# Spreading a norm's factors over the partitions with a transpose in place of a product

### What is the reference?

```python
def rms_norm(x, g):
    xf = x.astype(jnp.float32)
    y = xf * lax.rsqrt(jnp.mean(xf * xf, axis=-1, keepdims=True) + EPS)
    return (y * g.astype(jnp.float32)).astype(x.dtype)
...
# first block, layer l
h_lat = modulate(rms_norm(x_lat, g_mix[l]), sh1, sc1)
...
q = (rms_norm(c_q, p['g_q']) @ p['w_uq'])...
kv = (rms_norm(c_kv, p['g_kv']) @ p['w_ukv'])...
...
o_b = rms_norm(o_b, p['g_sub']) * (1.0 - lam_init)
...
h_lat = modulate(rms_norm(x_lat, g_ffn[l]), sh2, sc2)
x_lat = x_lat + gt2 * conv_ffn(h_lat, p)
...
# second block, layer l
h = rms_norm_2(x, norm1_g)
...
o_b = rms_norm_2(o_b, gla_norm_g).reshape(nbat, S, B_VWIDTH)   # over heads of 64
...
x = x + conv_glu_ffn(rms_norm_2(x, norm2_g), w_up, conv_w, conv_b, w_down)
```

### What was edited?

With one head, the spread of a tile is now one call of the transpose, with the broadcast column as its input and the identity as its other operand; it writes the same place of PSUM. With two heads the product stays. The order of the work, the semaphores and the buffers are the same.

```diff
                 pe.wait_ge(rstd_ready, norms.now())
                 for t in range(count):
-                    j = first + t
+                    j, o = first + t, ps[:, ACC_BANKS + t // QT, (t % QT) * P:(t % QT + 1) * P]
+                    if heads == 1:
+                        mm = nc.tensor.transpose(o, rstd[:, j:j + 1].to_broadcast([P, P]), col("ident", 0, P))
+                        continue
                     for h in range(heads):
                         n = P // heads
-                        mm = nc.tensor.matmul(ps[h * n:(h + 1) * n, ACC_BANKS + t // QT, (t % QT) * P:(t % QT + 1) * P],
+                        mm = nc.tensor.matmul(o[h * n:(h + 1) * n, :],
                                               rstd[:, j * heads + h:j * heads + h + 1].to_broadcast([P, n]),
                                               col("ident", 0, P), start=True, stop=True)
                 mm.then_inc(signal, 1)
```

### What does the profiler show before the change?

The page is one execution under the profiler, slowest core; times in us unless marked ns, Lnnn a source line. Parts: engine busy times, 40 slices in busy tenths (PEclk is TensorE's granted clock), DMA queues, the critical chain, the costliest instruction groups (busy, mean ns, idle before and its releaser), DMA issues.

```text
span 3457.2 us, 45971 instructions
## 1 busy us (share of the span) xinstructions
PE 3363.4 (97%) x18212; PEld 2719.8 (79%) x18212; DVE 2091.0 (60%) x3304; ACT 1318.5 (38%) x2084; POOL 123.0 (4%) x70
## 2 busy tenths in 40 slices
PE   7999999999999999999999999998999999999998
PEld 5866788888888887667787888876888887678887
DVE  5856663455577754555546775596566549756643
ACT  4454453333213323544434333446323334532222
POOL 0000000000000000000000000160000006000000
PEclk9999999999999999999999999999999999999999
DMA  6411111212262232101122333320233332123332
GB/s 261 151 44 44 49 55 68 62 55 67 97 237 97 80 116 67 43 19 43 55 92 86 96 97 108 97 86 32 86 97 95 104 104 85 44 68 97 96 98 97
DMA packets 79221, 300.56 MB, mean 87 GB/s; under 512 B 8784, under 2 KB 8912, under 8 KB 77904
## 3 DMA queue, kind: packets, MB, share of 16 engines
q1 hardware_dynamic: 77760, 291.47, 26.1%
q10 hardware_dynamic: 1296, 6.82, 0.5%
HBM read 296.16 MB, written 2.10 MB: 86 GB/s over the span
## 4 chain that ended last, share of the span: by engine, by line
PE 88%; DVE 7%; ACT 2%; issue 1%; DMA 1%; POOL 0%; SPq 0%; DVEq 0%; ACTq 0%
PE ps L758 24%; PE ps L760 24%; PE ps L759 24%; PE ps L1077 2%; PE ps L1119 2%; PE ps L1143 1%; PE ps L1157 1%; PE ps L1164 1%; PE ps L1134 1%; DVE work L2947 1%; DVE top L2946 1%; PE ps L1020 1%; PE ps L1022 1%; PE ps L1021 1%; PE ps L776 1%
## 5 line engine op out<-in xcount | busy, mean ns | idle before, releaser
L2203 DVE TENSOR_TENSOR split<-raw,split 128x1024 fp32r<-128x1024 f32 x406 | 497.1, 1225 | 767.0 <-ACT split L1597 766.2
L1597 ACT ACTIVATE split<-raw 128x1024 fp32r<-128x1024 f32 x436 | 460.2, 1056 | 732.8 <-PE ps L760 661.3
L758 PE MATMUL ps<-h,split 128*128 128x512 f32 x1320 | 521.6, 395 | 0.0
L760 PE MATMUL ps<-h,split 128*128 128x512 f32 x1320 | 514.1, 389 | 0.0
L759 PE MATMUL ps<-h,split 128*128 128x512 f32 x1320 | 513.9, 389 | 0.0
L758 PE MATMUL ps<-h_hl,split 128*128 128x512 f32 (+1 forms) x752 | 283.8, 377 | 11.9 <-DVE h_hl L2283 8.6
L758 PEld LDWEIGHTS ps<-h,split 128*128 128x128 f32 x1320 | 247.8, 188 | 58.9 <-issue 6.9
L759 PEld LDWEIGHTS ps<-h,split 128*128 128x128 f32 x1320 | 247.9, 188 | 53.7 <-issue 3.3
L760 PEld LDWEIGHTS ps<-h,split 128*128 128x128 f32 x1320 | 247.7, 188 | 52.1
L760 PE MATMUL ps<-h_hl,split 128*128 128x512 f32 (+1 forms) x752 | 265.7, 353 | 0.0
L759 PE MATMUL ps<-h_hl,split 128*128 128x512 f32 (+1 forms) x752 | 265.5, 353 | 0.0
(11 more groups left out here) (441 smaller groups left out, 6349.0 us busy)
## 6 DMA issues: line engine op xcount, KB each, us to landing
raw<-wstream SPq DMA_DIRECT2D x442, 512.0 KB, 3.5
ada_t<-ada_w SPq DMA_DIRECT2D x80, 512.0 KB, 4.6
first_w<-ada_first SPq DMA_DIRECT2D x4, 2048.0 KB, 25.2
x<-x_in SPq DMA_DIRECT2D x1, 3072.0 KB, 13.2
x<-x_in ACTq DMA_DIRECT2D x1, 3072.0 KB, 10.9
ada_c<-c_in SPq DMA_DIRECT2D x2, 1024.0 KB, 5.2
out<-x SPq DMA_DIRECT2D x8, 256.0 KB, 2.0
par<-params SPq DMA_DIRECT2D x1, 1345.0 KB, 6.4
```

Source lines behind the costliest of these rows:

```text
L758: nc.tensor.matmul(o, wh, a[0], start=first, stop=False)
L760: return nc.tensor.matmul(o, wl, a[0], start=False, stop=last)
L1597: nc.scalar.activation(split_of(n)[:, 0, :], raw[:, n % RAW_SLOTS, :], copy).then_inc(hi_split, 1)
L2203: nc.vector.tensor_tensor(split_of(n)[:, 1, :], raw[:, n % RAW_SLOTS, :], split_of(n)[:, 0, :].bitcast(F32), ALU.subtract).then_inc(split_ ...
```

### What were the times without the change?

| | us |
|---|---|
| median of three runs | 3458.23 (3457.04 to 3459.3) |
| profiled execution, own time | 3459.02 |
| span of its trace | 3457.2 |
| TensorE busy (PE) | 3363.4 (97% of the span) |
| TensorE weight load busy (PEld) | 2719.8 (79%) |
| VectorE busy (DVE) | 2091.0 (60%) |
| ScalarE busy (ACT) | 1318.5 (38%) |
| mean granted TensorE clock | 0.991 of full speed |

### Did it help?

About level: a run takes 0.2% less time than it did.

The kernel with the transposes took 3452.7 us (median of 17 runs, 3446.6 to 3457.5) beside 3459.3 us of the kernel before in the same sessions: the ratio is 0.998, with a 95% interval of 0.9973 to 0.9987, or 4.5 to 9.3 us. One of the 17 runs of the kernel before, 3759.9 us, is a slow one and not in the ratio. The change is a gain, and about six tenths of the 11.5 us that were forecast. The profiled execution itself took 3455.2 us with a span of 3453.1 us, 4.1 us shorter than the span before; its mean granted clock was 0.988, where the 17 runs had 0.9906 on average and the kernel before 0.9908 (mean of the 53 runs whose clock is on record), so this one profile understates the change.

What follows compares the result with a forecast made beforehand. The prediction took TensorE to bound the kernel where the change acts. About 98 tiles at 0.107 us gave 10.5 us, the last norm about 1.0 us: 11.5 us saved, so 3447.0 us, between 3442 and 3454.

Steps and rivals of the forecast that it cites:

- the 11.5 us that were forecast: Whole program: 10.5 us from about 98 tiles at the upper clock plus about 1.0 us from the last norm, 0.33%.
- one record and one weight load from each of 108 tiles: One-head spreads: 216 matmul records and as many weight loads, two per product; a transpose is one record; nothing added or moved.
- The price of a tile: In one-head spreads, a product holds TensorE 0.2125 us a tile, a transpose 0.105 us, saving 0.107 us.
- The last norm: Four tiles at the end, 2.07 us as eight records near half speed, should give back about 1.0 us.
- what a spread no longer takes comes off the end almost whole: Spreads stand mid-stream on TensorE's chain, so later products or VectorE's scaling start that much sooner.
- TensorE's 88% of the chain: TensorE's share of the chain of work that ended last, taken to show TensorE bounds where the change acts.
- waits for VectorE that a sooner start doesn't shorten: A smaller loss at the end of some spreads, given no size.
- priced these tiles at the upper clock: About 98 tiles were taken to run at the upper clock, saving 0.107 us each, 10.5 us.
- The first norm: Six tiles in a stage where TensorE also waits for weights to be loaded; nothing counted.
- the strongest way to no gain: Shorter bursts idle TensorE while VectorE scales; granted clock falls, half speed for 24 us costs 12 us, time stays 3458.

### Why the direction was right and the size too large

**The cause of the gain.** The prediction took one record and one weight load from each of 108 tiles. That held: the kernel with the transposes has 108 TensorE records less, and it took 3452.7 us where the kernel before took 3459.3 (ratio 0.998, 0.9973 to 0.9987). With each transpose issued twice it took 3460.5 us, no better than before; with a product in one pass in its place 3452.8 us. So the gain is the second pass of the float32 product, a record and a weight load a tile; that the record left is a transpose adds nothing that these medians show.

**The price of a tile.** Forecast were 0.2125 us for a product, 0.105 us for a transpose, 0.107 us saved. Measured at the raised norms of the second block: eight products hold TensorE for 1.70 us, eight transposes for 0.79 us, so 0.114 us a tile. The last norm, where nothing else runs, became shorter by 0.97 us of 1.0 forecast.

**The step that failed: that what a spread no longer takes comes off the end almost whole.** It was argued from TensorE's 88% of the chain, and that share is an average. The prediction did name waits for VectorE that a sooner start doesn't shorten, as a smaller loss and without a size; they were the largest miss. In five spreads, 46 of the 108 tiles and 46 x 0.107 = 4.9 us of the forecast, VectorE doesn't start to scale when the spread ends: it first finishes the low half of the next weight slab, an instruction of 1.23 us that ScalarE's half releases. The second layer's low-rank norm, in the trace before:

```profile
1375.35 2.39 PE L813 MATMUL ps<-par,rstd 128*128 128x128 f32 x20
1377.12 1.23 DVE L2203 TENSOR_TENSOR split<-raw,split 128x1024 fp32r<-128x1024 f32 x1 [5.29 <-ACT split L1597]
1378.26 1.40 DVE L2302 SCALAR_TENSOR_TENSOR unL<-cq,par,ps 128x512 f32<-128x512 f32 x2
...
1386.40 0.50 PE L758 MATMUL ps<-cq_hl,split 128*128 128x512 f32 x1 [1.46 <-DVE ckv_hl L2280]
```

and after:

```profile
1369.20 1.25 PE L812 MATMUL ps<-par,rstd 128*128 128x128 f32 x10
1370.97 1.23 DVE L2206 TENSOR_TENSOR split<-raw,split 128x1024 fp32r<-128x1024 f32 x1 [3.71 <-ACT split L1600]
1372.11 1.40 DVE L2305 SCALAR_TENSOR_TENSOR unL<-cq,par,ps 128x512 f32<-128x512 f32 x2
...
1380.26 0.50 PE L758 MATMUL ps<-cq_hl,split 128*128 128x512 f32 x1 [2.60 <-DVE ckv_hl L2283]
```

The spread is 1.14 us shorter, the split starts 1.77 us behind the spread's start in both, the scaling follows it, and TensorE waits 2.60 us in place of 1.46 us for the rows that VectorE scales. From 1373 to 1400 us the work takes 27.03 us before and 27.07 us after. Between the two halves of the first layer's head norm TensorE had no wait before; after, the second half begins with one:

```profile
545.45 0.76 PE L812 MATMUL ps<-par,rstd 128*128 128x128 f32 x5 [1.12 <-DVE oB_hl L2283]
```

With the transpose in these five spreads alone the kernel gained nothing (3463.6 us, ratio 1.0007, 0.9998 to 1.0016); with the product back in these five and the transpose in the other 62 tiles it kept the whole gain (3450.6 us, ratio 0.9975, 0.9965 to 0.9986). That shows that these five, 4.9 us of the forecast, brought nothing. 11.5 - 4.9 = 6.6 us is also what the medians differ by, but the agreement to a tenth is luck: there are two smaller misses on the other side and a loss by the clock, both below, and with 3.4 us of idle products put into both kernels the medians differ by 10.6 us.

**Two norms of six tiles paid more than forecast.** There the spread does end what VectorE waits for. Ahead of the first feed-forward part, before:

```profile
733.65 2.93 PE L813 MATMUL ps<-par,rstd 128*128 128x128 f32 x12 [0.64 <-DVE rstd L2265]
733.77 1.23 DVE L2203 TENSOR_TENSOR split<-raw,split 128x1024 fp32r<-128x1024 f32 x1 [0.17 <-ACT split L1597]
736.62 2.19 DVE L2302 SCALAR_TENSOR_TENSOR unN<-x,gain,ps 128x256 f32<-128x256 f32 x4 [1.62 <-PE ps L813]
```

and after:

```profile
732.82 1.10 PE L812 MATMUL ps<-par,rstd 128*128 128x128 f32 x6 [0.64 <-DVE rstd L2268]
732.94 1.23 DVE L2206 TENSOR_TENSOR split<-raw,split 128x1024 fp32r<-128x1024 f32 x1 [0.18 <-ACT split L1600]
734.08 2.18 DVE L2305 SCALAR_TENSOR_TENSOR unN<-x,gain,ps 128x256 f32<-128x256 f32 x4
```

The prediction priced these tiles at the upper clock, but the twelve records ran at a granted clock of 0.50 and took 2.93 us, and VectorE waited 1.62 us for them. The six are done before VectorE's split is, so the scaling starts 2.97 us behind the spread's start before and 1.26 us after: 1.71 us gained where 0.64 us were forecast, and 1.38 us at the other such norm. Now that the spread is shorter than the split, a still shorter one should bring nothing here either; no run tried that.

**The first norm**, for which nothing was counted, gained some 0.7 us where the granted clock was the same (39.34 us for the stretch from 20 to 60 us before, and 38.67 us in an execution with the transposes that had the same falls there, that of the kernel with four idle products from 172 us on).

**The clock.** The prediction held a fall of the granted clock behind shorter bursts for the strongest way to no gain, at 12 us. Such a fall came at two of the five spreads, and cost about 1.8 us. Between the halves of the second layer's head norm, before (the second half's spread, and the 6 us from there: window, us; busy us and records of each engine; granted clock; DMA share; GB/s):

```profile
1711.30 2.05 PE L813 MATMUL ps<-par,rstd 128*128 128x128 f32 x16 [1.06 <-DVE oB_hl L2280]
1711.00:1717.00 6.00, 5.58 (x31) 4.63 (x32) 3.00 (x5) 1.87 (x4) 0.00 (x0) 1.00 0.10 41
```

and after:

```profile
1705.24 1.16 PE L812 MATMUL ps<-par,rstd 128*128 128x128 f32 x8 [1.98 <-DVE oB_hl L2283]
1705.00:1711.00 6.00, 5.76 (x23) 4.77 (x24) 2.94 (x5) 1.55 (x3) 0.00 (x0) 0.72 0.10 40
```

TensorE waits 0.92 us longer for VectorE, and then the clock is lower. All four profiled executions with one record a tile in the first half have this fall, and none of the four with two records. The stretch from 1700 to 1725 us took 24.98 us after and 23.79 us with the product put back in the five spreads. In the norm ahead of the second layer's feed-forward part three of the four with one record have a fall and none of those with two, 20.6 beside 20.0 us. Other falls, far from any spread, came and went between executions, and the profiled one of the kernel with the transposes had many (mean clock 0.988 beside 0.991), which is why the spans differ by 4.1 us only. Over all runs the means are 0.9906 and 0.9908, and 216 transposes in place of the products had 0.9913, so on average the change cost no clock that these runs can show. Summed over the stretches at equal clock the gains are some 9 us, and some 7 us with the two falls; the measured 4.5 to 9.3 us is not split further.

### What carries over to other kernels?

A float32 product with the identity only to move a column costs two passes; a transpose of the same broadcast column costs one, here 0.099 in place of 0.2125 us a tile. A one-pass product costs one too (0.106 us), but the form measured here did not give the right output. Before a saving on the engine that bounds the kernel is multiplied by its count, look at each place for what the consumer does first: where it has other work that outlasts the shortened step, and the bounding engine waits for that consumer a little later, the saving comes back as a wait. Before a difference of a few microseconds between two traces is explained, compare their granted clocks stretch by stretch.

### What did the runs show of the hardware?

A transpose is recorded with 272 ns, much as a matmul of its size is (the products' median was 275 ns), but eight in a row start 0.1 us apart, so the recorded time says little of what one costs in a row. The Trainium skill, in TensorE: Matmul & The Clock Gate, Part 4: PE-mode transpose, gives about 275 ns for one within a kernel, beside a measurement in bf16; the traces' 272 ns, in float32, agree. Runs of one kernel differ by more than 10 us (3446.6 to 3457.5 us after), and the time goes with the granted clock: runs at 0.988 took 3456.3 us on average, runs at 0.992 took 3448.3 us. Stretches at half speed fall on the same work in some executions and not in others: the work ahead of the second block's attention ran at a granted clock of 0.57 in the trace after, and at 1.00 before and when four idle products, eight records 0.43 us apart, had been put in 2.2 ms earlier.
